# Mixture-of-experts combine: gate weights applied as expert outputs leave PSUM, residual rows summed by an accumulating gather DMA

### What is the reference?

```python
def hierarchical_moe(xn, wg, bg, we, be, w_gate, w_up, w_down):
    # top-1 group, then top-2 experts of that group; every token has two experts
    ...
    top_w = jax.nn.softmax(top_v, axis=-1) * g_w
    gates = ...                       # (tokens, 16), two non-zero entries each
    hg = jnp.einsum('nd,edf->nef', t, w_gate)
    hu = jnp.einsum('nd,edf->nef', t, w_up)
    h = jax.nn.silu(hg) * hu * gates[:, :, None]
    y = h.reshape(N, N_EXPERTS * D_EXPERT) @ w_down.reshape(N_EXPERTS * D_EXPERT, D)

def reference(...):
    for layer in range(2):
        if layer == 1:
            k, v, F = shared_kv(h, kv_norm, w_k, w_v, w_f, b_f)   # rmsnorm(h) @ w_v, ...
        h = h + (pool_mixer or forgetting_attention)(rmsnorm(h))
        h = h + hierarchical_moe(rmsnorm(h), ...)
    return rmsnorm(h, final_norm)
```

### What does the change do?

The gate weights are spread over the slots by 16 matmuls (slot_of times wt_of, the weights in three bf16 parts that add up to the float32 value), as the token numbers already were; the result ws holds, for each block, one weight per slot. ScalarE's copy of a block's output out of PSUM takes it as its per-partition scale. The two gathers of a token tile then add straight into the residual tile (compute_op=add), the second after the first has landed, and yg and VectorE's weighted sums are gone. In layer 0 the spills of tiles 2 to 7 and the later w_v loads wait for the last tile's sum, xhat is made by VectorE and no longer by ScalarE, and w_v's first product follows the third tile's transposes and no longer the fourth's. The helper tiles blk_of (now bf16) and slot_of move to other addresses.

```diff
...
@@ -146,10 +145,12 @@
         put([("lgT", [P, S], F32)], B, B + REG)
         put([("xg", [P, 2, D], F32), ("xT_hi", [P, 2, D], F32R),
              ("xT_lo", [P, 2, D], F32R)], A, A + 3 * CH * 4)
-        put([("slot_of", [P, 2 * T, P], BF16)], A, A + REG)
+        put([("blk_of", [P, 2 * T, NB], BF16), ("wt_of", [P, 2 * T, 3, NB], BF16)], A + 3 * 4096, A + 4 * 4096)
+        put([("slot_of", [P, 2 * T, P], BF16)], A + 5 * 4096, A + 6 * 4096)
         put([("y", [P, 2, D], F32), ("act", [P, FE], F32), ("silu", [P, FE], F32), ("aT_hi", [P, FE], F32R),
              ("aT_lo", [P, FE], F32R), ("t4", [P, T, G], F32), ("gw", [P, T], F32), ("m1", [P, T], F32),
-             ("e2", [P, T], F32), ("tok_i", [P, NB], I32), ("tab_i", [P, 3, NB], I32)], B, B + 2 * CH * 4)
+             ("e2", [P, T], F32), ("ws", [P, NB], F32), ("wt_rest", [P, 2, T], F32),
+             ("wt_part", [P, 3, 2, T], BF16), ("tok_i", [P, NB], I32), ("tab_i", [P, 3, NB], I32)], B, B + 2 * CH * 4)
 
         put([("lg", [P, T, G + NE], F32), ("gm", [P, T], F32), ("gi", [P, T], F32), ("og", [P, T, G], F32),
              ("t16", [P, T, NE], F32), ("es", [P, T, E], F32), ("m2", [P, T], F32),
@@ -158,7 +159,7 @@
              ("cum", [P, T + 1, NE], F32), ("cmp", [P, NB * NE], F32), ("nb", [P, NE], F32),
              ("end", [P, NE], F32), ("base", [P, NE], F32), ("zero", [P, NE], F32), ("pf", [P, T, NE], F32),
              ("pos", [P, 2, T], F32), ("part_i", [P, 2, 2 * T], I32), ("part", [P, 2, 2 * T], F32),
-             ("blk_of", [P, 2 * T, NB], F32), ("tok_of", [P, 2 * T, 2, NB], BF16), ("tok", [P, NB], F32),
+             ("tok_of", [P, 2 * T, 2, NB], BF16), ("tok", [P, NB], F32),
              ("tab", [P, 3, NB], F32), ("bit", [P, NB], F32)], B + 2 * CH * 4, B + REG)
         moe_mem.append(m)
     io4 = small("io4", [P, 4])
...
@@ -630,10 +632,13 @@
 
             proj_load(sp, 0)
             for t in range(T):
-                sp.wait_ge(y_added, t + 1)
+                if t == 2:
+                    sp.wait_ge(y_added[T - 1], 32)
+                    proj_load(sp, 1)
+                sp.wait_ge(y_added[t], 32)
                 sp.dma_start(h_d[t * P:(t + 1) * P, :], h0[:, t, :]).then_inc(h_moved[t], 16)
-                if t in (3, 5, 7):
-                    proj_load(sp, (t - 1) // 2)
+                if t in (4, 7):
+                    proj_load(sp, 2 if t == 4 else 3)
 
             for d, row in ((q2_d, HD), (q2_d, HD + 1), (k2_d, HD + 2), (k2_d, HD + 3)):
                 sp.dma_start(d[:, row, :].rearrange("h (c n) -> h c n", n=P),
@@ -694,6 +699,7 @@
                 load_values(sp, hd + 3, 1)
             for t in range(T):
                 sp.wait_ge(oT_ps, t + 1)
+                sp.wait_ge(h_moved[t], 32)
                 sp.dma_start(h1[:, t, :], h_d[t * P:(t + 1) * P, :]).then_inc(h_moved[t], 16)
         sp.wait_ge(used[1], M_MOE1[1] + BLOCKS)
         sp.dma_start(fin_gain[:, :], final_norm.unsqueeze(0).partition_broadcast(P)).then_inc(gains_in, 16)
@@ -751,20 +757,24 @@
         pool.wait_ge(y_out[0], 16 * 16 * (L + 1))
         pool.wait_ge(y_out[1], 16 * 15 * (L + 1))
 
-        def gather_y(t):
-            if t >= 4:
-                pool.wait_ge(y_added, T * L + t - 3)
-            for j in range(2):
-                pool.indirect_dma_start(
-                    out=yg[t % 4][:, j, :], out_offset=None, in_=y_d[:, :],
-                    in_offset=bass.IndirectOffsetOnAxis(ap=pos_i[:, j, t:t + 1].bitcast(U32), axis=0),
-                ).then_inc(y_back[t % 4], 16)
+        def add_y(j, t):
+            if j:
+                pool.wait_ge(y_added[t], 16 + 32 * L)
+            pool.indirect_dma_start(
+                out=(h0, h1)[L][:, t, :], out_offset=None, in_=y_d[:, :],
+                in_offset=bass.IndirectOffsetOnAxis(ap=pos_i[:, j, t:t + 1].bitcast(U32), axis=0),
+                compute_op=ALU.add,
+            ).then_inc(y_added[t], 16)
 
         for t in range(4):
-            gather_y(t)
+            add_y(0, t)
         for t in range(T):
+            add_y(1, t)
             if t + 4 < T:
-                gather_y(t + 4)
+                add_y(0, t + 4)
+            if t >= 3:
+                rsqrt_tile(pool, t - 3)
+        for t in range(T - 3, T):
             rsqrt_tile(pool, t)
 
     @block.gpsimd
@@ -859,7 +869,9 @@
 
             if not isinstance(b, int) or b >= 2:
                 act.wait_ge(y_out[par], y_count(L, b, par))
-            act.activation(m["y"][:, par, :], banks(5, 2), ACT.Copy).then_inc(y_act, 1)
+            if isinstance(b, int) and b == 0:
+                act.wait_ge(ws_done, L + 1)
+            act.activation(m["y"][:, par, :], banks(5, 2), ACT.Copy, scale=m["ws"][:, bass.ds(b, 1)]).then_inc(y_act, 1)
 
         mask = fresh_mask(act, L)
 
...
@@ -963,43 +975,34 @@
         act_moe(act, 0)
 
         hi(act, *PROJ[0], gain_kv)
-        for t in range(T + 2):
+        def v_copy(c, t):
+            n = T * c + t
+            act.wait_ge(v_ps, n + 1)
+            if n == 0:
+                for i in range(2):
+                    act.wait_ge(h_moved[i], 32)
+                act.wait_ge(xhat_done, 2)
+            if n >= 4:
+                act.wait_ge(v_out[n % 4], 16 * (n // 4))
+            act.activation(v_stage[:, n % 4, :, 0, :], ps[:, 4 + n % 4, 0:256].rearrange("p (h d) -> p h d", h=4),
+                           ACT.Copy).then_inc(v_hi_done, 1)
+
+        for t in range(T + 4):
             if t < T:
-                act.wait_ge(y_added, t + 1)
+                act.wait_ge(y_added[t], 32)
                 if t:
                     act.wait_ge(sq_done, 2 * T + t)
                 act.activation(square[:, :], h0[:, t, :], ACT.Square, accum_out=sumsq[:, t:t + 1])\
                    .then_inc(sq_done, 1)
             if 1 <= t <= T:
-                if t >= 3:
-                    act.wait_ge(hT_ps, t - 2)
-                act.wait_ge(inv_done, 2 * T + t)
-                act.activation(xhat[:, (t - 1) % 2, :], h0[:, t - 1, :], ACT.Copy, scale=inv[:, t - 1:t])\
-                   .then_inc(xhat_done, 1)
-            if t >= 2:
-                act.wait_ge(hT_ps, t - 1)
-                act.activation(hT_hi[:, :, (t - 2) * P:(t - 1) * P],
-                               banks(2 * (t % 2), 2).rearrange("p (k n) -> p k n", k=K), ACT.Copy)\
+                act.wait_ge(hT_ps, t)
+                act.activation(hT_hi[:, :, (t - 1) * P:t * P],
+                               banks(2 * ((t - 1) % 2), 2).rearrange("p (k n) -> p k n", k=K), ACT.Copy)\
                    .then_inc(hT_hi_done, 1)
-
-        def v_copy(c, t):
-            n = T * c + t
-            act.wait_ge(v_ps, n + 1)
-            if n == 0:
-                for i in range(2):
-                    act.wait_ge(h_moved[i], 16)
-                act.wait_ge(xhat_done, 2)
-            if n >= 4:
-                act.wait_ge(v_out[n % 4], 16 * (n // 4))
-            act.activation(v_stage[:, n % 4, :, 0, :], ps[:, 4 + n % 4, 0:256].rearrange("p (h d) -> p h d", h=4),
-                           ACT.Copy).then_inc(v_hi_done, 1)
-
-        for t in range(4):
-            v_copy(0, t)
-        act.wait_ge(y_added, T)
-        hi(act, *PROJ[1], gain_kv)
-        for t in range(4, T):
-            v_copy(0, t)
+            if t >= 4:
+                v_copy(0, t - 4)
+            if t == T:
+                hi(act, *PROJ[1], gain_kv)
         act.wait_ge(gains_in, 16 * 4)
         for k in range(K):
             act.activation(wf_hi[:, k, :], wf_raw[:, k, :], ACT.Copy, scale=gain_kv[:, k:k + 1]).then_inc(wf_done, 1)
@@ -1100,7 +1103,7 @@
         router_T(act, 1, T - 1)
         act_moe(act, 1)
         for t in range(T):
-            act.wait_ge(y_added, T + t + 1)
+            act.wait_ge(y_added[t], 64)
             if t:
                 act.wait_ge(sq_done, 4 * T + t)
             act.activation(fin_junk[:, :], h1[:, t, :], ACT.Square, accum_out=sumsq[:, t:t + 1]).then_inc(sq_done, 1)
@@ -1118,12 +1121,11 @@
         dve.scalar_tensor_tensor(out=m["xn"][:, t % 2, :], in0=(h0, h1)[L][:, t, :], scalar=inv[:, t:t + 1],
                                  in1=m["gain"][:, :], op0=ALU.mult, op1=ALU.mult).then_inc(xn_done, 1)
 
-    def dve_moe(dve, L, follow):
+    def dve_moe(dve, L):
 
         m = moe_mem[L]
         base = M_MOE[L]
         N = L * BLOCKS
-        h = (h0, h1)[L]
 
         def do(ins):
             link(dve, "dve", ins)
@@ -1231,6 +1233,22 @@
             do(dve.tensor_tensor(wt[:, 0, :], m["m1"][:, :], m["gw"][:, :], ALU.mult))
             do(dve.tensor_tensor(wt[:, 1, :], wt[:, 0, :], m["e2"][:, :], ALU.mult))
 
+            do(dve.tensor_copy(m["wt_part"][:, 0, :, :], wt[:, :, :]))
+            do(dve.tensor_tensor(m["wt_rest"][:, :, :], wt[:, :, :], m["wt_part"][:, 0, :, :], ALU.subtract))
+            do(dve.tensor_copy(m["wt_part"][:, 1, :, :], m["wt_rest"][:, :, :]))
+            do(dve.tensor_tensor(m["wt_part"][:, 2, :, :], m["wt_rest"][:, :, :], m["wt_part"][:, 1, :, :],
```

(93 more changed lines are left out.)

### What did one profiled run look like?

How to read it: one execution, slowest core, us unless ns; L and a number is a source line. 1 busy time by engine, 2 the same in 40 slices (tenths; PEclk the granted TensorE clock), 3 DMA queues, 4 the chain that set the end, 5 groups by cost and what they waited for, 6 DMA issues and landing times.

```text
span 1449.0 us, 24378 instructions
## 1 busy us (share of the span) xinstructions
PE 1209.5 (83%) x7344; PEld 1042.3 (72%) x7344; DVE 787.4 (54%) x1114; ACT 681.9 (47%) x1079; POOL 210.9 (15%) x360
## 2 busy tenths in 40 slices
PE   3892999999368999999789999998999299999930
PEld 3881787878266998778568888888998188787730
DVE  4446766765364322222168888884222656656827
ACT  4231766765364231221167777774013167566722
POOL 4002111111351220000000011010001111111026
PEclk9995899999779999999989999999999599999975
DMA  8812989985582354445655444522302189798837
GB/s 287 269 59 67 383 288 347 331 338 194 222 303 80 90 180 127 150 127 150 175 147 143 131 139 121 143 89 98 124 30 88 58 326 347 241 336 304 340 123 287
DMA packets 114952, 281.89 MB, mean 195 GB/s; under 512 B 15216, under 2 KB 48624, under 8 KB 114800
## 3 DMA queue, kind: packets, MB, share of 16 engines
q1 hardware_dynamic: 100576, 229.41, 46.7%
q0 software_dynamic: 14080, 50.34, 10.1%
q10 hardware_dynamic: 144, 0.52, 0.1%
HBM read 274.99 MB, written 74.45 MB: 241 GB/s over the span
## 4 chain that ended last, share of the span: by engine, by line
PE 74%; DVE 7%; issue 5%; ACT 4%; DMA 4%; POOL 3%; SPq 2%; ACTq 0%; DVEq 0%; POOLq 0%
PE ps L404 18%; PE ps L406 17%; PE ps L405 17%; PE ps L1519 5%; PE ps L1759 3%; PE ps L1746 2%; PE ps L1775 2%; POOL yg L758 2%; PE ps L1747 2%; PE ps L1776 2%; PE ps L1534 2%; DMA xn_d<-xn 2%; DVE w_lo L381 1%; PE ps L1784 1%; ACT w_hi L378 1%
## 5 line engine op out<-in xcount | busy, mean ns | idle before, releaser
L381 DVE TENSOR_TENSOR w_lo<-raw,w_hi 128x2048 fp32r<-128x2048 f32 x70 | 159.7, 2289 | 54.1 <-ACT w_hi L378 49.2
L404 PE MATMUL ps<-w_hi,xT_hi 128*128 128x512 f32 x368 | 153.6, 417 | 16.6 <-DVE xT_lo L1236 9.7
L378 ACT ACTIVATE w_hi<-raw 128x2048 fp32r<-128x2048 f32 x66 | 125.9, 1914 | 67.0 <-DMA raw<-in_w_up 36.0
L406 PE MATMUL ps<-w_hi,xT_lo 128*128 128x512 f32 x368 | 147.0, 400 | 0.0
L405 PE MATMUL ps<-w_lo,xT_hi 128*128 128x512 f32 x368 | 145.8, 396 | 0.0
L1429 DVE TENSOR_REDUCE neg_max<-ps 128x1 f32<-128x1024 f32 (+7 forms) x128 | 96.6, 756 | 39.3 <-PE ps L1748 26.5
L1060 ACT ACTIVATE group_hi<-ps 128x512 fp32r<-128x512 f32 (+2 forms) x192 | 87.7, 491 | 55.5 <-PE ps L1759 55.4
L1437 DVE TENSOR_TENSOR group_lo<-ps,group_hi 128x512 fp32r<-128x512 f32 (+2 forms) x192 | 100.5, 551 | 13.4 <-ACT group_hi L1060 11.8
L404 PE MATMUL ps<-hT_hi,w_hi 128*128 128x512 f32 x256 | 100.4, 392 | 2.1 <-issue 2.1
L406 PE MATMUL ps<-hT_hi,w_lo 128*128 128x512 f32 x256 | 99.7, 390 | 0.0
L405 PE MATMUL ps<-hT_lo,w_hi 128*128 128x512 f32 x256 | 99.7, 390 | 0.0
(11 more groups left out here) (228 smaller groups left out, 3142.7 us busy)
## 6 DMA issues: line engine op xcount, KB each, us to landing
raw<-in_w_gate SPq DMA_DIRECT2D x76, 512.0 KB, 4.1
raw<-in_w_up SPq DMA_DIRECT2D x76, 512.0 KB, 5.2
raw<-in_w_down SPq DMA_DIRECT2D x76, 512.0 KB, 7.4
y_d<-y SPq DMA_DIRECT2D x46, 512.0 KB, 9.3
raw_third<-in_w_gate SPq DMA_DIRECT2D x32, 512.0 KB
raw_third<-in_w_up SPq DMA_DIRECT2D x32, 512.0 KB
raw_third<-in_w_down SPq DMA_DIRECT2D x32, 512.0 KB
xn_d<-xn SPq DMA_DIRECT2D x16, 512.0 KB, 2.6
```

The source lines that it names most:

```text
L378: act.activation(w_hi[:, s, :], raw_at(s, which, L), ACT.Copy).then_inc(hi_done[s], 1)
L381: dve.tensor_tensor(w_lo[:, s, :], src, w_hi[:, s, :].bitcast(F32), ALU.subtract).then_inc(lo_done[s], 1)
L404: pe.matmul(o, a_hi, b_hi, start=first, stop=False)
L406: return pe.matmul(o, a_lo, b_hi, start=False, stop=last)
```

### How fast was the old version?

| | |
|---|---|
| device time, median of 3 | 1454.13 us (1451.7 to 1454.57) |
| the profiled execution | 1451.13 us, span 1449.0 us |
| mean granted TensorE clock | 0.926 of full speed |
| TensorE busy | 1209.5 us, 83% |
| VectorE busy | 787.4 us, 54% |
| ScalarE busy | 681.9 us, 47% |
| GpSimd busy | 210.9 us, 15% |
| share of the chain that ended last | PE 74%, DVE 7%, issue 5%, ACT 4%, DMA 4%, POOL 3% |

### Faster or slower?

Run time went up by 1.2%.

The kernel after takes 1471.68 us (median of 4, 1470.66 to 1473.04) beside 1453.64 us for the kernel before (median of 4, the three executions above and one more); the ratio is 1.012, 95% interval 1.0103 to 1.0136. It is 18 us slower.

What follows compares the result with a forecast made beforehand. It took VectorE to hold TensorE in first blocks, TensorE to starve at layer 0's hand-over, and VectorE's sums, then GpSimd's issue, to pace the tail. +7, -8 and -6 sum to -7: 1447 us, range 1434 to 1467.

Steps and rivals of the forecast that it cites:

- First blocks: First block of each expert stage: 1 us of VectorE's new work shows, matmuls 2 us, adds 0.5: +3.5 us a layer, +7.
- Layer 0's hand-over from the experts to w_v: Layer 0's experts to w_v: loads and spills held back, v after the third tile, first v product about 8 us sooner.
- Tail: Kernel's end: 16 gather issues with five inverse roots about 26 us, last landing 7 later; 33 to 34 us, -6.
- The way to the slower side: Gathers in tail and layer 0: adding halves speed, 2.5 us each, tail 50 us, about 1465 us; slower side's chance 0.31.
- The second gather's wait for the first landing: Each tile's two gathers: a smaller loss, landing 7.8 us after issue, which four tiles in flight should cover.

### Why was the prediction wrong: an adding gather moves 209 GB/s where a plain one moves 346?

**Main cause.** With the adding gathers replaced by plain ones into buffers that nobody sums (the experts' outputs are left out of the residual), and everything else of the change left, the kernel took 1445.1 us, 0.45% less than the kernel before beside it; with adds it takes 1471.7 us, 1.2% more. So adding by DMA costs 24 us by the two ratios and 27 by the times. The DMA view shows how: plain gathers alone moved 3.46 MB in 10 us (346 GB/s), adding ones 3.77 MB in 18 us (209 GB/s), with all 16 engines full in every slice. Sixteen gathers of 512 KB, each 2.5 us, are 40 us of the DMA engines in each layer, where plain ones, 1.5 us each, would be 24 (estimates from these rates). The loss falls where the gathers are awaited: with adds the tail took 58.4 us, with plain gathers 41.6 (16.8 us), and layer 0's way from the first gather to w_v's last product 156.2 against 146.7 us (9.5 more).

Point by point:

- *First blocks, +3.5 us a layer, +7 in all, for spreading the gate weights over the slots.* The total came near, the place did not: this half put alone into the kernel before cost 6.1 us (interval of the ratio 1.0027 to 1.0051). VectorE's extra work delayed TensorE's first product by 1.0 us counted from the routing, as forecast; the 16 weight matmuls took 0.85 us and not 2. But at the end of layer 0's experts nothing of it was left (271.4 us from routing to first gather with and without it), while layer 1's took 2.7 us longer in the single trace. Where the 6 us lie is open, so it is in part luck that 7 came near.
- *Layer 0's hand-over from the experts to w_v, -8 us, with loads and spills held back and w_v starting after the third tile.* The failed step: the gathers were counted at the plain one's DMA time. The mechanism was there: with plain gathers the first w_v product came 26.7 us after the first gather, where the kernel before needed 34.5, so 7.8 us sooner. With adding gathers it came after 35.0 us, and the gain was gone.
- *Tail, -6 us.* The failed step again. The count went by GpSimd's issue, 16 times 1.24 us with five inverse roots between, and let the last gather land 7 us later. With plain gathers the last tile was complete after 35.0 us, near the 33 to 34 forecast. With adding ones it took 51.8: the issue alone rose to 1.86 us (1.56 and 0.30 between), 30 us for 16, but even that was faster than the engines' 2.5 us, and gathers landed 11 to 12 us after their issue (median), not 7.
- *The way to the slower side.* It was named: half speed, 2.5 us a gather, 50 us in the tail, 1465 us, with the slower side at 0.31. That is what happened, to the number for the gather (2.5 us) and near it for the last tile (51.8 us). By its own terms that case adds up to 1468 us and not 1465 (1454 + 7 for the weights - 3 for layer 0 + 10.3 for the tail), already past the range's end of 1467. The rest of the way to 1471.7 is layer 0, for which 3 us of gain were still counted and which lost about 1. No row showed an adding gather, and the sum took the plain one's landing time for it.
- *The second gather's wait for the first landing* was held to be small, and it was: GpSimd stood 1.4 us at the first one of the tail and 2.0 us at the last. With all eight first gathers issued ahead, so that none of the tail waits, the kernel took 1472.2 us, and the engines again moved 209 GB/s. The wait can't be dropped altogether: the Trainium skill, DMA: Bandwidth & Descriptors, Rules for kernel authors, says that an accumulating DMA reads its destination and writes it later, so that another accumulate's write that lands in between is lost. No run here leaves the wait out. This reading of the destination would also account for the lower rate. The traces show the size (209 against 346 GB/s), but no run here separates a second read from a slow adder, so why the rate falls stays open.
- *Holding back w_v's loads and the spills* is not where the gain went: with both issued as in the kernel before it took 1473.9 us, and from the first gather to w_v's last product 160.3 us against 156.2.

What the change took away was worth something, but less than what it put in. In the middle of the kernel before's tail a tile took 4.5 us. VectorE had 3.9 us of work in it (2.60 of sums, 1.28 of final norm) and waited 0.7 for GpSimd's inverse root, and GpSimd in turn issued two gathers and made one root without a longer pause; neither waited for a gather to land.

```profile
1422.80 2.60 DVE L1297 SCALAR_TENSOR_TENSOR h<-yg,wt,h 128x1024 f32<-128x1024 f32 x2
...
1426.12 1.29 DVE L1508 SCALAR_TENSOR_TENSOR fin_out<-h,inv,fin_gain 128x1024 f32<-128x1024 f32 x1 [0.72 <-POOL inv L719]
...
1427.32 2.60 DVE L1297 SCALAR_TENSOR_TENSOR h<-yg,wt,h 128x1024 f32<-128x1024 f32 x2
```

With plain gathers that nobody sums a tile was complete every 3.2 us ((1436.79 - 1414.48) / 7), and the tail took 41.6 us and not 46.2; the new order of gathers and inverse roots on GpSimd has its part in that. In layer 0 the way from the first gather to w_v's last product fell from 155.3 to 146.7 us, which holds the held-back loads and the earlier start of w_v too. Those 13 us, less the 6 us that the weights cost, are near the 6.9 us by which that kernel was faster than the kernel before, though its layer 1 ran other tokens. The adds then took 16.8 and 9.5 us back, for some 16 us more of DMA time in each layer, at the two places where the DMA engines were the ones waited for.

### What carries over to other kernels?

Before moving an addition from an engine into a DMA, ask who is waited for at that place. Here the gathers were on the path and the DMA engines nearly full, an adding gather of float32 rows cost 1.7 times a plain one, and two VectorE operations of 1.3 us a tile beside the transfers were the better buy: the tail took 46.2 us with them and 58.4 us with adding gathers. And where the sum of a forecast needs the duration of an operation that no row shows, the range has to hold the times that both possible values give.

### What did the runs show of the hardware?

- An adding indirect gather of 128 rows of 4 KB, DRAM to SBUF in float32: 2.5 us of the 16 engines (209 GB/s), 11 to 12 us from issue to landing with others in flight. The plain one took 1.5 us (346 GB/s, gathers alone) and landed after 5.8 us there, 7.2 us in the kernel before.
- GpSimd's instruction for it took 1.56 us, the plain one's 0.94 us.
- A product of 128 x 1,536 in bf16 with two broadcast operands took 1.76 us on VectorE, and one of 128 x 512 took 0.69 us with its first operand in float32 and also with it in bf16: nothing was won by the narrower type.
- ScalarE's copy of 128 x 1,024 out of PSUM took 1.005 us, and 1.098 us with a scale read from SBUF.
- A stage of the same code took 271.3, 271.4, 271.8, 272.0 and 275.1 us in single executions of five kernels, so a stage's difference of that size in one pair of traces is no finding.
